# One product of a decoder trunk turned round: the small operand becomes stationary, in four column strips

## The edit

The roles are swapped. The queries become the stationary operand, padded to 32 columns per sample: DVE clears a tile `q_own` and writes each sample's four decayed queries at the columns that belong to it, so that a slice of 32 columns holds zeros but for four. The states move, 256 columns at a time. Four samples stand in the four column strips of the array at once (output partitions 0, 32, 64, 96), and two rounds of samples (h) and two halves of the key dimension (d) accumulate: 16 matmuls a group, in one block of their own behind chunk 5 of round r + 2. ACT copies the result (128 by 256) to `state_o`. Before the last product of `o0` and of `o1`, a matmul with a constant table `fold` adds the four strips together and transposes the result into its place. `q_own` lies where the attention's `probs` were, so DVE waits for the transposes of `probs1` (`pT1`) before it clears the tile. `o0` and `o1` are opened by the prompt's product.

```diff
-              ("pv0", 6), ("pv1", 7), ("samp_pT", 5), ("o0", 6), ("samp_pv", 4), ("o1", 7), ("kr_tok", 5),
+              ("pv0", 6), ("pv1", 7), ("samp_pT", 5), ("samp_pv", 4), ("state_q", 6), ("o0", 6), ("o1", 7), ("kr_tok", 5),
...
# ACT, behind the copies of samp_pv
+                    filled(act, "state_q", layer, g)
+                    copy_out(state_o[:], "state_q", PAIR)
                     split(r + 3, 1, 2)
...
# DVE
-                    dve.drain()
-                    nc.vector.tensor_tensor(
-                        q_dec[:], q_rot[:, :, NP:T],
-                        over_pair(table("qdecay")[:, bass.ds(g * NS, NS)]), ALU.mult).then_inc(qr_ready, 1)
                     invert_sum(1)
...
-                    split(r + 2, 0, 3)
+                    split(r + 2, 0, 1)
+
+                    filled(dve, "pT1", layer, g)
+                    nc.vector.memset(q_own[:], 0.0)
+                    dve.drain()
+                    for d in range(2):
+                        ins = nc.vector.tensor_tensor(
+                            q_own[:, d, :].rearrange("p (b x) -> p b x", b=DB)[:, :, 0:DT],
+                            q_rot[:, d, NP:T].rearrange("p (b t) -> p b t", b=DB),
+                            table("qdecay")[:, bass.ds(g * NS, NS)].rearrange("p (b t) -> p b t", b=DB), ALU.mult)
+                    ins.then_inc(qr_ready, 1)
+                    split(r + 2, 1, 3)
...
# PE: every beside=lambda n: state_times_q(...) goes
-                    in_pair(r + 2, 0, pair + 1, 5, 6, beside=lambda n: state_times_q(0, n + 8))
+                    in_pair(r + 2, 0, pair + 1, 5, 6)
+
+                    pe.wait_ge(qr_ready, done + 1)
+                    pe.wait_ge(state_loaded, done * 32 + 32)
+                    fill("state_q")
+                    for h in range(2):
+                        for d in range(2):
+                            for j in range(DB // 2):
+                                b = 2 * j + h
+                                ins = nc.tensor.matmul(bank("state_q", PAIR, NS, 0, NS * j),
+                                                       q_own[:, d, NS * b:NS * b + NS], st[:, 2 * b + d, :],
+                                                       start=(h + d == 0), stop=(h + d == 2))
+                    is_filled(ins, "state_q")
...
+                    copied(pe, "state_q", layer, g)
                     pe.wait_ge(v_hi_ready, done + 1)
                     for v in range(2):
                         dims = slice(P * v, P * v + P)
                         name = f"o{v}"
-                        nc.tensor.matmul(bank(name, NP), vr_tok[:, 0, dims], ret_sT[:, 0:NP], start=False,
+                        fill(name)
+                        nc.tensor.matmul(bank(name, NP), vr_tok[:, 0, dims], ret_sT[:, 0:NP], start=True,
                                          stop=False, skip_group_check=True)
...
+                        nc.tensor.matmul(bank(name, NS, P, NP), state_o[:, dims], table("fold"), start=False,
+                                         stop=False, skip_group_check=True)
```

More of the change, by code:

```diff
@@ L72 @@
                   ("head_rows", 64), ("cos", T), ("sin", T), ("decay", RH * NP), ("qdecay", RH * NS), ("decay_s", RH * NS),
-                  ("kdecay_s", RH), ("own_rows", DB), ("own", 4 * NS)):
+                  ("kdecay_s", RH), ("own_rows", DB), ("own", 4 * NS), ("fold", NS)):
     TABLES[_name] = (_at, _at + _n)
@@ L164, in hybrid_trunk @@
         samp_sT = over("samp_sT", [P, 64])
+        state_o = nc.alloc_sbuf_tensor_at("state_o", [P, PAIR], F32, offset=at[0])
         samp_p = over("samp_p", [64, P + NS])
@@ L185, in hybrid_trunk @@
         sin_std = over("sin_std", [P, T])
-        q_dec = over("q_dec", [P, 2, NS])
         k_own = nc.alloc_sbuf_tensor_at("k_own", [P, OWN, PAIR], F32R, offset=at[0])
@@ L190, in hybrid_trunk @@
         kcT = over("kcT", [P, 4, P])
+        q_own = nc.alloc_sbuf_tensor_at("q_own", [P, 2, DB * (NS + DT)], F32, offset=at[0])
         probs = [over(f"probs{h}", [P, NP + P]) for h in range(2)]
@@ L948, in _, with products @@
         def _(pe):
-            def products(r, a, x_hi, x_lo, kt0=0, kt_x=0, j0=0, j1=8, sizes=FULL, kts=KT, ready=None,
-                         beside=None):
+            def products(r, a, x_hi, x_lo, kt0=0, kt_x=0, j0=0, j1=8, sizes=FULL, kts=KT, ready=None):
                 for j in range(j0, j1):
@@ L973, in products @@
                                 ins.then_inc(ring_used[q], 1)
-                            if beside is not None:
-                                beside(4 * (j - j0) + 2 * t + c)
             def acc_free(a, layer, pair):
@@ L1001, in _, with in_pair @@
                 r0 = layer * ROUNDS
-                def in_pair(r, a, n, j0=0, j1=8, first=False, beside=None):
+                def in_pair(r, a, n, j0=0, j1=8, first=False):
                     def ready(k0, size):
@@ L1007, in in_pair @@
                         acc_free(a, layer, n)
-                    products(r, a, xg_hi, xg_lo, j0=j0, j1=j1, ready=ready if first else None,
-                             beside=beside)
+                    products(r, a, xg_hi, xg_lo, j0=j0, j1=j1, ready=ready if first else None)
                 in_pair(r0, 0, 0, first=True)
@@ L1123, in _ @@
                                                   ident[0:64, 0:64]), "samp_pT")
[L1125 to L1135, removed]
+                    in_pair(r + 2, 0, pair + 1, 3, 5)
                     copied(pe, "samp_pT", layer, g)
@@ L1155, in _ @@
                     is_filled(ins, "kr_tok")
-                    in_pair(r + 2, 0, pair + 1, 6, 7, beside=lambda n: state_times_q(0, n + 12))
+                    in_pair(r + 2, 0, pair + 1, 6, 7)
                     fill("kr_copies")
@@ L1160, in _ @@
                     is_filled(ins, "kr_copies")
-                    fill("o1")
-                    in_pair(r + 2, 0, pair + 1, 7, 8, beside=lambda n: state_times_q(1, n))
+                    in_pair(r + 2, 0, pair + 1, 7, 8)
                     fill("ret_s")
@@ L1172, in _ @@
                     is_filled(ins, "ret_s")
-                    in_pair(r + 3, 1, pair + 1, 0, 2, beside=lambda n: state_times_q(1, n + 4))
+                    in_pair(r + 3, 1, pair + 1, 0, 2)
                     pe.wait_ge(vr_ready, done + 1)
@@ L1185, in _ @@
                     is_filled(ins, "vr_copies")
-                    in_pair(r + 3, 1, pair + 1, 2, 3, beside=lambda n: state_times_q(1, n + 12))
-                    in_pair(r + 3, 1, pair + 1, 3, 4)
+                    in_pair(r + 3, 1, pair + 1, 2, 4)
                     copied(pe, "ret_s", layer, g)
                     copied(pe, "vr_tok", layer, g)
+                    copied(pe, "state_q", layer, g)
                     pe.wait_ge(v_hi_ready, done + 1)
@@ L1453, in shape_tables @@
     put("own_rows", tiled[:, None] // DT == np.arange(DB)[None, :])
+    put("fold", tiled[:, None] == row[None, :])
     batch = (np.arange(64) // 16) % 2
```

## The computation

```python
def _retention_chunk(state, q, k, v):          # samples: B = 8, C = 4, dk = dv = 256, H = 4 heads
    ...
    o = jnp.einsum('bhnm,bmhv->bhnv', s, v)
    q_decay = jnp.exp((idx[:, None] + 1.0) * lg[None, :])
    o = o + jnp.einsum('bnhd,bhdv->bnhv', q, state) * q_decay[None, :, :, None]
    ...
```

## Baseline

| what | value |
| --- | --- |
| median of three runs | 2784.15 us (2774.39 to 2784.89) |
| span of the profiled execution | 2771.3 us; the page gives no time of its own around it |
| PE busy | 2692.2 us, 97% of the span |
| DVE busy, ACT busy | 1498.9 us (54%), 1247.4 us (45%) |
| records of L1128 | 512, in 8 groups of 64 |
| mean granted TensorE clock | 0.983 |

### Its profile

The page is one execution under the profiler, slowest core; times in us unless marked ns, Lnnn a source line. Parts: engine busy times, 40 slices in busy tenths (PEclk is TensorE's granted clock), DMA queues, the critical chain, the costliest instruction groups (busy, mean ns, idle before and its releaser), DMA issues.

```text
span 2771.3 us, 54196 instructions
## 1 busy us (share of the span) xinstructions
PE 2692.2 (97%) x19946; PEld 2666.1 (96%) x19946; DVE 1498.9 (54%) x2371; ACT 1247.4 (45%) x2229; POOL 175.6 (6%) x219
## 2 busy tenths in 40 slices
PE   5899999999999999999999999999999999999997
PEld 5899999999999999999999999999999999999997
DVE  5346656655555555445455655566555555545445
ACT  3345554544444444444444544445444444444443
POOL 3400001100000000000020000010000000000000
PEclk8999999999999999999999989999999999999998
DMA  6836655555555555555555545555555555555554
GB/s 162 255 110 186 190 182 163 161 167 164 162 162 171 162 164 166 155 157 158 159 168 184 176 147 168 158 182 167 161 166 166 166 160 167 166 160 157 156 161 136
DMA packets 425972, 458.96 MB, mean 166 GB/s; under 512 B 16317, under 2 KB 414989, under 8 KB 425840
## 3 DMA queue, kind: packets, MB, share of 16 engines
q1 hardware_dynamic: 407488, 404.38, 47.7%
q0 software_dynamic: 14432, 48.36, 6.0%
q10 hardware_dynamic: 3984, 5.32, 0.5%
HBM read 434.53 MB, written 27.53 MB: 167 GB/s over the span
## 4 chain that ended last, share of the span: by engine, by line
PE 63%; issue 30%; DMA 2%; DVE 2%; DVEq 1%; POOLq 1%; ACT 1%; ACTq 0%; SPq 0%
PE ps L966 20%; PE ps L970 19%; PE ps L968 19%; DMA raw<-w_in 2%; PE ps L1128 1%; DVE w_lo L642 1%; DVE xg_lo L654 1%; PE ps L1206 1%; PE ps L1215 1%; PE ps L1167 0%; PE ps L985 0%; PE ps L1144 0%; PE ps L1196 0%; DVEq L895 0%; POOLq L1290 0%
## 5 line engine op out<-in xcount | busy, mean ns | idle before, releaser
L642 DVE TENSOR_TENSOR w_lo<-raw,w_hi 128x512 fp32r<-128x512 f32 x1572 | 1076.8, 694 | 961.1 <-ACT w_hi L358 944.9
L358 ACT ACTIVATE w_hi<-raw 128x512 fp32r<-128x512 f32 x1572 | 959.4, 620 | 1201.8 <-PE ps L970 1155.4
L966 PE MATMUL ps<-xg_hi,w_hi 128*128 128x288 f32 x4224 | 1287.7, 305 | 37.4 <-DVE w_lo L642 33.1
L968 PE MATMUL ps<-xg_lo,w_hi 128*128 128x288 f32 x4224 | 1257.9, 298 | 0.0
L970 PE MATMUL ps<-xg_hi,w_lo 128*128 128x288 f32 x4224 | 1257.2, 298 | 0.0
L966 PEld LDWEIGHTS ps<-xg_hi,w_hi 128*128 128x128 f32 x4224 | 803.8, 190 | 44.7 <-DVE w_lo L642 32.5
L968 PEld LDWEIGHTS ps<-xg_lo,w_hi 128*128 128x128 f32 x4224 | 805.0, 191 | 0.5
L970 PEld LDWEIGHTS ps<-xg_hi,w_lo 128*128 128x128 f32 x4224 | 803.2, 190 | 0.0
L966 PE MATMUL ps<-cat_hi,w_hi 128*128 128x288 f32 x1024 | 304.4, 297 | 15.4 <-DVE w_lo L642 15.4
L970 PE MATMUL ps<-cat_hi,w_lo 128*128 128x288 f32 x1024 | 303.0, 296 | 0.0
L968 PE MATMUL ps<-cat_lo,w_hi 128*128 128x288 f32 x1024 | 303.0, 296 | 0.0
(11 more groups left out here) (196 smaller groups left out, 1378.4 us busy)
## 6 DMA issues: line engine op xcount, KB each, us to landing
raw<-w_gate_up SPq DMA_DIRECT2D x352, 512.0 KB, 3.6
raw<-w_in SPq DMA_DIRECT2D x178, 512.0 KB, 3.8
raw<-w_down SPq DMA_DIRECT2D x160, 512.0 KB, 3.7
raw<-w_o SPq DMA_DIRECT2D x64, 512.0 KB, 4.4
st<-state POOLq DMA_DIRECT2D x16, 1024.0 KB, 9.3
new_rs<-st POOLq DMA_DIRECT2D x16, 1024.0 KB, 7.0
raw<-w_down SPq DMA_DIRECT2D x32, 256.0 KB, 2.9
yT<-x_res ACTq DMA_DIRECT2D x4, 576.0 KB, 3.1
```

The costliest lines, as they stand in the source:

```text
L358: nc.scalar.activation(w_hi[q][:, 0:n, :], raw[s][:, n * (j % 2):n * (j % 2) + n, :], ACT.Copy).then_inc(hi_ready[q], 1)
L642: nc.vector.tensor_tensor(w_lo[q][:, 0:n, :], raw[s][:, n * (j % 2):n * (j % 2) + n, :], w_hi[q][:, 0:n, :].bitcast(F32), ALU.subtract).th ...
L966: nc.tensor.matmul(out, w_hi[q][:, t, cols], x_hi[:, x, :], start=(k == 0), stop=False, skip_group_check=True)
L968: nc.tensor.matmul(out, w_hi[q][:, t, cols], x_lo[:, x, :], start=False, stop=False, skip_group_check=True)
```

## Expected

PE was taken to bound the eight groups. PE's savings, -38.2 us (-4.77 a group), and the clock's, -20.4, make -58.6 us, so 2784.15 becomes 2726 us; range 2714 to 2760.

## Measured

The edit saved 2.3% of the run time.

The changed kernel takes 2713.95 us (median of four runs, 2711.3 to 2715.43) against 2783.55 us for the kernel before (four runs, 2774.39 to 2784.89), which is 0.9768 of it, with a 95% interval of 0.9745 to 0.9792. That is 69.6 us less.

The account below looks back on a forecast made before the run.

Parts of the forecast that it names:

- PE is the bound of a group: In the eight groups, suppliers wait for PE: what PE no longer issues shortens the group; summed to -4.77 us each.
- The old product: 32 state matmuls a group at 0.225 us each: 7.20 us of PE removed.
- The block: 16 new matmuls on PE, four strips side by side: 1.65 us a group, plus 0.33 into the strips and out.
- The fold: Two matmuls a group adding up the strips: 0.225 us each at most, 0.45 us of PE.
- The hidden parts: DVE's clearing (0.75 us) and wait, ACT's copy (0.39 us): covered by other work, costing nothing.
- The clock: Five groups' clock falls at samp_pv vanish once its neighbouring slots have no state matmuls: all 20.4 us won.
- The mis-sized term: Whole kernel: the runs' median stands 12.9 us above the profiled span, and this was carried over to the forecast.
- A: Rival: strips overlap but the clock still falls around samp_pv: -38.2 us, 2746 us; chance 0.17.
- C: Rival: the new matmuls' strips run one after the other: +0.18 us a group, 2785 or 2765 us; chance 0.12.
- D: Rival: each change of strip among the new matmuls costs 0.21 us: +3.5 a group, 2812 or 2792 us; chance 0.06.
- B: Rival: the new matmuls' passes start in program order: -2.92 us a group, 2740 or 2760 us; chance 0.15.

Follow-up runs that it names:

- the run with two: Changed kernel with its block of 16 matmuls cut in two, the half of h = 1 moved behind chunk 6: 2715.0 us.
- one strip: Changed kernel with all 16 matmuls writing the same strip (output partitions 0 to 31): 2755.8 us.
- strip by strip: Changed kernel with j as the outermost loop, all four matmuls of strip 0 first, then strips 1, 2 and 3: 2736.5 us.
- four in a row: Changed kernel with, for each h and strip, both halves of the key dimension one after the other: 2714.0 us.
- three and one: Changed kernel with three matmuls of a strip in a row, strip after strip, then the fourth of each: 2723.8 us.

## Afterwards

### Why the prediction was right

The steps held, most of them closely. **PE is the bound of a group:** what was taken off PE came off the group, 4.67 us where -4.77 was summed. **The old product** was put at 7.20 us a group and cost 6.96. **The block**, 1.65 and 0.33 for the strips, together 1.98: from the L980 before it to the slot behind the transposes pass 318.12 - 315.62 = 2.50 us, of which that L980 (0.13) and the transposes (0.39 before) would be needed anyway, so 1.98. That the sum agrees so well is partly luck: a pass takes 0.216 us and not 0.206, so eight turns are 1.73, which leaves 0.25 for the strips, while one block more costs 0.33 in the run with two. **The fold** was sized too high, 0.45: it moves L1211 some 0.14 us away from L1207, twice a group (0.46 now, 0.32 before, from L1198 to L1200), so 0.29; 1.98 + 0.29 = 2.27 fits the 2.29 of the kernel without the product. (The kernel before, at these two places:

```profile
335.18 0.64 PE L1153 MATMUL ps<-cst,k_rot 128*128 128x128 f32 x4
335.57 0.38 PE L966 MATMUL ps<-xg_hi,w_hi 128*128 128x288 f32 x1
...
352.66 0.38 PE L1198 MATMUL ps<-ret_sT,vr_tok 128*128 128x128 f32 x2
352.98 0.40 PE L1200 MATMUL ps<-ret_sT,vr_tok_s 32*128 32x32 f32 x2
```

The rows of after stand in the section on the result.) **The hidden parts**, DVE's clearing and wait, ACT's copy, stayed hidden; PE's wait for DVE is the same 0.5 us.

**The clock** was the boldest step, and the runs bear out its reason from three sides: moving the thin slots away from `samp_pv` keeps the clock up, putting them back beside it lets it fall, and shortening `samp_pv` between thin slots keeps it up as well. In these kernels it takes both. What exactly the chip weighs there was not tried.

**The mis-sized term** is the last: "The median of the runs stands 12.9 above the profiled span; I carry that over." For every run made since, time and span are listed together, and 1.5 to 1.6 us lie between them (2715.43 and 2713.9 for the profiled execution after; 2773.80 and 2772.2 for one of before). The profiled execution of before would so have had some 2773 us; it was one of the quicker ones. The other 11 us of the median are most likely time at the lower clock, which the change gives back too; the clocks of the runs behind that median are not on record, but elsewhere the runs of before go with their clocks: on one chip from 2763.8 us at a mean of 0.987 to 2800.1 at 0.973, with 0.980 at 2780.0 and at 2784.1, against 0.983 in the profiled execution. The runs of the changed kernel lie between 2711.3 and 2715.4, at 0.991 to 0.992. With 2773 as the start, the sum gives 2714. The stated range reaches down to the measured time only through the 9.8 us that it allows for the scatter of the three runs; that the change would take this scatter away was not forecast, so there is luck in it.

Of the rivals, A (the clock still falls) and C and D (strips in turn, or a drain at each change) did not come about; C is what one strip alone costs, +0.66 us a group where +0.18 was worked out, and D's price is out, since four strips change within 30 ns. B, passes strictly in program order, did not come about either: here four strips begin within 30 ns while the second passes of the first three wait, and with four passes in a row even whole matmuls of later strips begin ahead of earlier ones. The rule that the Trainium skill gives in "TensorE: Matmul & The Clock Gate", Part 3, "What overlaps and what doesn't", that matmuls start strictly in program order, does not agree with these starts in different strips. Order still matters, by 2.66 us a group between the changed kernel's order and strip by strip, and the changed kernel has an order that never fills a strip's room before the other strips are served.

### What to carry to other kernels

A product with a handful of moving columns per stationary tile can cost far more than its work: here 4 columns took 0.22 us, where a slot of three matmuls with 288 columns takes 0.40. Where the small side fits into 32 columns, as here, try it as the stationary one, with four products in the four column strips; in one strip alone the swap gained nothing on PE. Write the loop so that neighbouring matmuls go to different strips, and put such a block beside others in the same strips (0.28 us a group here). Before pricing a gain, see whether the old code lets the clock fall in places: moving the thin slots away from the other short matmuls gave 21.5 us here without one instruction less, while the whole old product cost 8 x 6.96 = 56 us. And a median over several runs of such a kernel is not the time of the profiled execution.

### What the hardware showed that was not expected

An account that fits all five orders: passes are handed out in program order, each strip takes them into a room of its own, with one running and three waiting, and a pass for a full strip holds up all behind it. With 0.216 us a pass it gives 1.51, 1.51, 2.81, 4.10 and 6.70 us from the first start to the last, and 1.56, 1.59, 2.92, 4.22 and 6.72 were measured (changed order, four in a row, three and one, strip by strip, one strip). It was made from four of them; only three and one was forecast by it. Every matmul here has two passes, so a room counted in matmuls, one running and one waiting, gives the same five times: which of the two it is stays open. Only f32 matmuls with 32 stationary and 256 moving columns were tried. And four moving streams of f32 are read side by side almost without loss: eight passes in each of four strips take 1.56 us from the first start to the last, 0.22 a pass, where one strip alone has 0.216.
